# A router that reads the raw residual sum and routes each tile by itself, a weight load held back, and token copies on two engines

## What was changed

The raw residual sum is turned and fed to the router. `a2_col` is multiplied into the router's weights once; the shift becomes a bias by one matmul; the reciprocal root is applied to the logits. ScalarE makes the normalised rows for the store to DRAM. Routing runs tile by tile, and counting too. The load of expert 5 waits for the first four gathers. The copies of expert 0's turned tokens are divided between ScalarE and VectorE, in two banks. The last mixing matmuls are in a different order.

```diff
 sync
             sp.wait_ge(x2_ready, 2 * T)
+            for b in range(XG):
+                sp.wait_ge(gathered[b], 16)
             load_expert(sp, 5)
 scalar
-            def norm2(t):
...
-                link(act.activation(row, x_sb[:, t, :], ACT.Square, accum_out=stat[:, 2, t:t + 1]))
...
-                act.dma_start(xn_rows[t * P:(t + 1) * P, :], row).then_inc(xn2_stored[t % 2], 16)
-            def h2_out(t):
...
+            def x2_turned_out(t):
                 act.wait_ge(xn2_turned, t + 1)
+                act.copy(y_cat[:, KC // 2:KC, t * P:(t + 1) * P], ps[:, 5, :].rearrange("p (k n) -> p k n", k=KC // 2)
+                         ).then_inc(h2_act, 1)
+            def normed2(t):
+                act.wait_ge(x2_rstd, t + 1)
+                link(act.activation(xn2[:, t % 2], x_sb[:, t, :].rearrange("p (n k) -> p k n", k=KC), ACT.Copy,
+                                    scale=stat[:, 7, t:t + 1]))
+                act.dma_start(xn_rows[t * P:(t + 1) * P, :], xn2[:, t % 2].rearrange("p k n -> p (k n)")
+                              ).then_inc(xn2_stored[t % 2], 16)
+            square2(0)
+            square2(1)
+            x2_turned_out(0)
+            normed2(0)
+            x2_turned_out(1)
+            normed2(1)
+            square2(2)
+            x2_turned_out(2)
+            normed2(2)
+            square2(3)
+            x2_turned_out(3)
+            normed2(3)
...
-            turn_out(xt[:, 0], 0, xg_turned, 1, xt_ready)
+            act.wait_ge(xg_turned, 1)
+            for k in range(KC // 2, KC):
+                last = act.activation(xt[:, 0, k, :], ps[:, 5, (k - KC // 2) * SLOTS:(k - KC // 2 + 1) * SLOTS], ACT.Identity,
+                                      bias=mod_col[:, 0, k:k + 1], scale=a2_col[:, k:k + 1])
+            last.then_inc(xt_ready, 1)
 vector
+            link(dve.tensor_tensor(shifted, w_router[:], mod_col[:, 0, :].unsqueeze(2).to_broadcast([P, KC, NR]), ALU.mult))
+            link(dve.reduce_sum(w_shift, shifted.rearrange("p k n -> p n k"), AX_X))
+            dve.tensor_tensor(w_router[:], w_router[:], a2_col[:].unsqueeze(2).to_broadcast([P, KC, NR]), ALU.mult
+                              ).then_inc(a2_ready, 1)
...
+            def route_tile(t):
                 dve.wait_ge(logits_done, t + 1)
...
+                dve.scalar_tensor_tensor(logits[:, t, :], ps[:, 6, 0:NR], stat[:, 7, t:t + 1], b_router[:],
+                                         ALU.mult, ALU.add).then_inc(logits_ready, 1)
...
+                dve.tensor_tensor(hot16[:, t, :], hot_t[:, 0, :], hot_t[:, 1, :], ALU.add).then_inc(hot_ready, 1)
+                dve.wait_ge(hot_ready, t + 1)
+            dve.wait_ge(router_bias, 1)
+            link(dve.tensor_tensor(b_router[:], b_router[:], ps[:, 6, 0:NR], ALU.add))
             residual(0)
             residual(1)
...
+            x2_turned_in(0)
+            route_tile(0)
+            x2_turned_in(1)
             residual(2)
+            route_tile(1)
+            x2_turned_in(2)
+            route_tile(2)
             residual(3)
+            x2_turned_in(3)
+            route_tile(3)
+            dve.sem_inc(diff_ready, T)
...
+            dve.wait_ge(xg_turned, 1)
+            for k in range(KC // 2):
+                last = dve.tensor_scalar(xt[:, 0, k, :], ps[:, 0, k * SLOTS:(k + 1) * SLOTS],
+                                         a2_col[:, k:k + 1], mod_col[:, 0, k:k + 1], ALU.mult, ALU.add)
+            last.then_inc(h2_dve, 1)
 tensor
             for t in range(2):
                 for h in range(2):
                     mix(t, h, 0)
-            pe.wait_ge(router_packed, 1)
+            pe.wait_ge(a2_ready, 2)
+            pe.matmul(ps[:, 6, 0:NR], ones[:], w_shift, start=True, stop=True, skip_group_check=True
+                      ).then_inc(router_bias, 1)
             mix_all(2, 0)
-            turn_xn2(0)
+            turn_x2(0)
             mix_all(2, 1)
+            pe.wait_ge(router_bias, 1)
             route(0)
-            turn_xn2(1)
+            turn_x2(1)
             mix_all(3, 0)
             route(1)
-            turn_xn2(2)
-            mix_all(3, 1)
+            count(0)
+            turn_x2(2)
+            pe.wait_ge(x2_ready, 4)
+            mix(3, 1, 1)
             route(2)
-            turn_xn2(3)
+            mix(3, 1, 0)
+            count(1)
+            turn_x2(3)
+            count(2)
             route(3)
```

More of the change, by code:

```diff
@@ L138, in build_block @@
         ln_root = ring_at(o + 7680, S)[0:2 * 32]
+        w_shift = ring_at(o + 6144, NR)
         xn2 = ring_at(o + 8192, 2 * D).rearrange("p (b k n) -> p b k n", b=2, k=KC)
@@ L157, in build_block @@
         group_mean = ring_at(4 * SLOT_W + 11040, 32)
+        hot16 = centre[:, 0:T * NE // 2].bitcast(F16).rearrange("p (t e) -> p t e", t=T)
+        expert_k = centre[:, 64:64 + 2 * T].rearrange("p (k t) -> p k t", k=2)
+        e_diff = centre[:, 72:72 + T]
+        neg_max = centre[:, 76:76 + T]
+        tile_tmp = conv_c[:].rearrange("p i n -> p (i n)")
+        coarse8, top_c, fine_s, top_f = (tile_tmp[:, 8 * j:8 * j + 8] for j in range(4))
+        top_ci, top_fi = (tile_tmp[:, 8 * j:8 * j + 8].bitcast(U32) for j in range(4, 6))
+        grp_hot = tile_tmp[:, 48:48 + G]
+        fine_m = tile_tmp[:, 56:56 + NE].rearrange("p (g e) -> p g e", g=G)
+        hot_t = tile_tmp[:, 88:88 + 2 * NE].rearrange("p (k e) -> p k e", k=2)
         xg = work[:, 0:XG * D].rearrange("p (b k n) -> p b k n", b=XG, k=KC)
@@ L166, in rt @@
             return a if dt == F32 else a.bitcast(dt)
-        coarse8 = rt(T * 8).rearrange("p (t n) -> p t n", t=T)
-        top_c = rt(T * 8).rearrange("p (t n) -> p t n", t=T)
-        top_ci = rt(T * 8, U32).rearrange("p (t n) -> p t n", t=T)
         c_exp = rt(T * 8).rearrange("p (t n) -> p t n", t=T)
-        neg_max = rt(T)
         p_grp = rt(T)
         grp = rt(T)
[L174 to L178, removed]
         gate_k = rt(2 * T).rearrange("p (k t) -> p k t", k=2)
-        expert_k = rt(2 * T).rearrange("p (k t) -> p k t", k=2)
-        e_diff = rt(T)
-        hot0 = rt(T * NE).rearrange("p (t e) -> p t e", t=T)
         hot1 = rt(T * NE).rearrange("p (t e) -> p t e", t=T)
         place = rt(T * (NE + 1)).rearrange("p (t e) -> p t e", t=T)
-        hot16 = rt(T * NE // 2, F16).rearrange("p (t e) -> p t e", t=T)
         row_vals = rt(T * NE, F16).rearrange("p (t e v) -> p t e v", t=T, v=2)
@@ L276, in build_block @@
         x2_root = sem("x2_root")
-        xn2_ready = sem("xn2_ready")
+        x2_rstd = sem("x2_rstd")
+        router_bias = sem("router_bias")
         xn2_stored = [sem(f"xn2_stored{b}") for b in range(2)]
@@ L284, in build_block @@
         logits_ready = sem("logits_ready")
-        neg_max_ready = sem("neg_max_ready")
         c_exp_ready = sem("c_exp_ready")
@@ L512, in _ @@
             link(pool.memset(xg, 0.0))
-            pool.wait_ge(logits_done, T)
-            link(pool.memset(xg_x, 0.0))
             def gather(e, b, r, wait_buffer):
@@ L537, in _ @@
                 gather(e, e % XG, e % ROWS, e >= XG)
+            link(pool.memset(xg_x, 0.0))
             pool.sem_inc(ov_free, 1)
@@ L678, in _, with square2 @@
                                scale=conv_c[:, i, TAPS + 1:TAPS + 2]).then_inc(conv_out, 1)
-            def norm2(t):
-                row = xn2[:, t % 2].rearrange("p k n -> p (k n)")
+            def square2(t):
                 act.wait_ge(x2_ready, 2 * t + 2)
@@ L685, in norm2 @@
                     act.wait_ge(xn2_stored[t % 2], 16)
-                    act.wait_ge(xn2_turned, t - 1)
-                link(act.activation(row, x_sb[:, t, :], ACT.Square, accum_out=stat[:, 2, t:t + 1]))
+                link(act.activation(xn2[:, t % 2].rearrange("p k n -> p (k n)"), x_sb[:, t, :], ACT.Square,
+                                    accum_out=stat[:, 2, t:t + 1]))
                 act.activation(stat[:, 3, t:t + 1], stat[:, 2, t:t + 1], ACT.Sqrt, bias=eps_col[:],
                                scale=1.0 / D).then_inc(x2_root, 1)
-                act.wait_ge(xn2_ready, t + 1)
-                act.dma_start(xn_rows[t * P:(t + 1) * P, :], row).then_inc(xn2_stored[t % 2], 16)
-            def h2_out(t):
+            def x2_turned_out(t):
                 act.wait_ge(xn2_turned, t + 1)
[L695 to L710, removed]
+                act.copy(y_cat[:, KC // 2:KC, t * P:(t + 1) * P], ps[:, 5, :].rearrange("p (k n) -> p k n", k=KC // 2)
[18 more added lines that the diff above has]
+            normed2(3)
+            act.wait_ge(diff_ready, T)
             for t in range(T):
@@ L713, in _ @@
                                accum_out=p_grp[:, t:t + 1]).then_inc(c_exp_ready, 1)
-            act.wait_ge(diff_ready, 1)
             act.activation(e_diff, e_diff, ACT.Exp).then_inc(diff_exp, 1)
             act.wait_ge(gt2_spread, 1)
+            act.wait_ge(logits_done, T)
             act.copy(gt2_exp, ps[:, 0, :]).then_inc(gt2_ready, 1)
@@ L923, in _ @@
```

(117 more changed lines are left out.)

## The computation

```python
x = x + gt1[:, None, :] * mix
h = modulate(rms_norm(x, g_ffn), sh2, sc2)          # rms_norm(x, g) * (1 + sc2) + sh2
coarse_p = softmax(t @ w_coarse + b_coarse)         # t = h as rows, 4 groups
grp, p_grp = argmax(coarse_p), max(coarse_p)
fine_logits = einsum("td,gde->tge", t, w_fine) + b_fine   # 8 experts per group
fine_sel = fine_logits of the chosen group
top_v, top_i = top_k(softmax(fine_sel), 2); top_v = top_v / sum(top_v)
for e in range(32):
    hid = silu(t @ w_gate[e]) * (t @ w_up[e])
    y = y + gates[:, e:e + 1] * (hid @ w_down[e])
x = x + gt2[:, None, :] * y
```

## Baseline

| what | value |
|---|---|
| time, median of 3 | 566.63 us |
| the profiled execution's own time | 563.55 us |
| its span | 561.8 us |
| PE busy | 460.2 us (82%) |
| DVE busy | 235.0 us (42%) |
| ACT busy | 155.3 us (28%) |
| HBM read and written | 154.94 MB and 12.85 MB |
| granted clock, 248 to 252 us and 252 to 256 us | 0.98 and 0.50 |
| granted clock, 276 to 280 us and 280 to 300 us | 0.61 and 1.00 |
| DMA share, 264 to 268 us and 280 to 300 us | 0.00 and 0.81 |

### Profiler output for the unedited kernel

How to read it: one execution, slowest core, us unless ns; L and a number is a source line. 1 busy time by engine, 2 the same in 40 slices (tenths; PEclk the granted TensorE clock), 3 DMA queues, 4 the chain that set the end, 5 groups by cost and what they waited for, 6 DMA issues and landing times. The chain is left out here.

```text
span 561.8 us, 7444 instructions
## 1 busy us (share of the span) xinstructions
PE 460.2 (82%) x2589; PEld 235.7 (42%) x2589; DVE 235.0 (42%) x469; ACT 155.3 (28%) x413; POOL 84.0 (15%) x109
## 2 busy tenths in 40 slices
PE   0859999999999999974689899269999998878800
PEld 0324443443335344653355455135555555445400
DVE  2120998599796425246322222112222222201147
ACT  5121000111400432223443343014443343233013
POOL 7000000000000000020322233102332323121100
PEclk9989999999999999995599899779999999889965
DMA  8999675374209971006279999989999999999365
GB/s 330 420 382 378 268 287 186 144 300 150 76 5 409 416 292 76 37 14 248 56 256 362 364 379 394 394 340 366 363 381 382 376 391 376 380 401 407 124 240 223
DMA packets 39388, 159.71 MB, mean 284 GB/s; under 512 B 7390, under 2 KB 8926, under 8 KB 28062
## 3 DMA queue, kind: packets, MB, share of 16 engines
q1 hardware_dynamic: 30688, 147.60, 68.4%
q0 software_dynamic: 5408, 8.43, 4.7%
q10 hardware_dynamic: 3230, 2.88, 1.5%
HBM read 154.94 MB, written 12.85 MB: 299 GB/s over the span
## 5 line engine op out<-in xcount | busy, mean ns | idle before, releaser
L1374 PE MATMUL ps<-ring,work 128*64 128x256 f32 x1056 | 130.4, 401 | 15.9 <-DMA ring<-in_w_up 10.2
L724 ACT ACTIVATE work<-ps,mod_col,a_col 128x64 f32<-128x64 f32 x264 | 81.4, 417 | 109.4 <-PE ps L1366 109.4
L1374 PEld LDWEIGHTS ps<-ring,work 128*64 128x64 f32 x1056 | 80.3, 144 | 54.0 <-issue 15.2
L1188 PE MATMUL ps<-ring 128*128 128x512 f32 x192 | 87.7, 614 | 2.8 <-DMA ring<-in_w_in 2.8
L821 DVE SCALAR_TENSOR_TENSOR work<-ring,conv_c,work 128x512 f32<-128x512 f32 x120 | 83.4, 746 | 1.2
L1032 DVE TENSOR_TENSOR work<-work,ps 128x128 f32<-128x128 f32 x33 | 9.5, 289 | 153.0 <-ACT work L730 153.0
L1386 PE MATMUL ps<-ring,work 128*64 128x512 f32 x264 | 65.0, 604 | 2.3 <-DVE work L1036 1.2
L1188 PEld LDWEIGHTS ps<-ring 128*128 128x128 f32 x192 | 36.9, 196 | 52.8 <-issue 47.6
L530 POOL DMA_INDIRECT y_rows<-work x32 | 34.4, 1074 | 152.3 <-DVE work L1041 150.0
L1277 PE MATMUL ps<-work 128*128 128x512 f32 x128 | 56.1, 594 | 0.0
L1134 PE MATMUL ps<-ring 128*32 128x512 f32 x192 | 25.2, 634 | 17.6 <-DMA ring<-in_w_ada 17.6
(11 more groups left out here) (178 smaller groups left out, 306.3 us busy)
## 6 DMA issues: line engine op xcount, KB each, us to landing
ring<-in_w_gate SPq DMA_DIRECT2D x32, 1024.0 KB, 18.9
ring<-in_w_up SPq DMA_DIRECT2D x32, 1024.0 KB, 23.2
ring<-in_w_down SPq DMA_DIRECT2D x32, 1024.0 KB, 20.3
ring<-in_w_ada SPq DMA_DIRECT2D x24, 1024.0 KB, 9.6
ring<-in_w_in SPq DMA_DIRECT2D x4, 2048.0 KB, 21.8
work<-in_w_out SPq DMA_DIRECT2D x1, 4096.0 KB, 13.2
ring<-y_rows SPq DMA_DIRECT2D x8, 512.0 KB, 7.2
x_sb<-in_x SPq DMA_DIRECT2D x4, 512.0 KB, 6.9
```

Source lines behind the costliest of these rows:

```text
L724: last = act.activation(dst[:, k, :], ps[:, bank, k * SLOTS:(k + 1) * SLOTS], ACT.Identity, bias=mod_col[:, 0, k:k + 1], scale=a2_col[:, k ...
L1188: last = pe.matmul(ps[:, bank, :], w[:, k, part], h_t[:, k, :], start=(k == 0), stop=(k == KC - 1))
L1374: last = pe.matmul(ps[SLOTS * j:SLOTS * (j + 1), bank, 0:2 * P].rearrange("p (g f) -> p g f", g=2), src[:, k, :], w[:, :, k, j * P:(j + 1) ...
```

## Measured

Faster: a run takes 0.9% less time than it did.

The changed kernel took 560.80 us, the median of 4 runs (560.23 to 562.21), against 566.24 us (4 runs, 565.23 to 566.81): ratio 0.991, 95% interval 0.9885 to 0.9934, 5.4 us less. On a second chip it took 561.27 against 565.46 us (0.9924, 0.9896 to 0.9952), 4.2 us less. 560.80 us is the lower edge of the range that was forecast. One edit of the change isn't named above: GpSimd's clearing of the spare buffer `xg_x`, which waited for the logits and stood before the gathers, now follows the first gathers.

What follows compares the result with a forecast made beforehand. Full DMA engines tie the end to the first reload, set by the serial chain from last residual through routing and first gather. Stalls against shorter router, routing and copies summed to 2.5 to 4.3 us earlier: 563.4 us, range 560.8 to 566.3.

Steps and rivals of the forecast that it cites:

- The end moves with the reload of the first slot, for the DMA engines are full, so 3.2 us less: Expert stretch: DMA share 1.02 at 377 GB/s, so the end moves with the first reload, issued at 283.10; 563.4 us predicted.
- Waiting for the bias costs about 2 us: Mixing of tile 2: VectorE's first residual waits for a bias matmul behind tiles 0 and 1; about 2 us of stall.
- The last residual ends near 253.2, the router's matmul starts near 255.6, at full or half clock: Before routing: residual ends near 253.2 (was 248.33), matmul starts near 255.6 (was 254.97), ends 257.5 to 259.2.
- Routing one tile takes 3.1 us: Routing to the one-hot: 14 small operations of 0.2 to 0.25 us, about 3.1 us instead of 5.7.
- The divided copies give 1.2 us: Expert 0's copies, half of the 4.83 us group, are shared by two engines and give 1.2 us.
- The router brings the rest: Last residual to one-hot: residual to router matmul 2.4 us instead of 6.6, one-hot at 260.8 to 262.5 instead of 264.27.
- The held load (expert 5's weights, loaded only after the first four gathers) lands in idle time and may take back half a microsecond: About when the first reload starts: the load lands in otherwise idle time and may take back half a microsecond.
- The sum is 2.5 to 4.3 us: Whole serial chain up to the first reload: all costs and savings together make it 2.5 to 4.3 us earlier.

## Looking back

### Why the time fell, and where the prediction was right and wrong

The prediction was 563.4 us, 3.2 less; the change brought 5.4 us on one chip and 4.2 us on another. The main cause is a shorter way from the first gather to the second reload of a weight slot (from there on the DMA engines are full and the end follows), and the part of the change that does it is the division of expert 0's token copies between ScalarE and VectorE. The kernel before with only that division, and the clearing of a spare buffer moved, took 561.15 us against 565.57 (ratio 0.9912, 0.9879 to 0.9945), by the medians as much as the whole change (0.9924, 0.9896 to 0.9952). With the whole change except the division it took 563.98 us (0.9962, 0.9931 to 0.9994). That puts the division at 2 to 4.4 us, the larger number with the moved clearing in it. In the traces, from the first gather to the second reload took 20.7 to 21.2 us in all four with the division and an undisturbed first gather, 24.4 us in the second trace of the kernel before and 24.5 us in the changed kernel without the division. An unusually quick execution of the kernel before (563.55 us) had 21.8 us without it.

- *The end moves with the reload of the first slot, for the DMA engines are full, so 3.2 us less.* Nearly right: in the first traces that reload was 3.4 us earlier. In ten traces the time from the second reload to the reading back of the experts' rows was 246.7 to 249.5 us. What failed is the word first: between first and second reload lay 6.85 us in some executions and 8.4 us or more in others. A delay of 8 us put ahead of the gathers raised the median by 11.2 us.
- *Waiting for the bias costs about 2 us.* Right where the clock held: TensorE stood for 1.81 us and mixed tile 2 in 7.13 us. In a second trace of the changed kernel it stood as long and then mixed in 8.83 us, at a granted clock of 0.84 and 0.74, so the wait cost 3.5 us there. The forecast had no term for that.
- *The last residual ends near 253.2, the router's matmul starts near 255.6, at full or half clock.* Right: 253.13, 255.22, half clock (3.60 us).
- *Routing one tile takes 3.1 us.* Right: 2.9 us from the first operation on the logits to the one-hot.
- *The divided copies give 1.2 us.* Right on the copies (1.29 us for 2.4), wrong on their worth. This is the term that was mis-sized: 4.4 us by the medians when made alone, 0.5 us of it from the moved clearing, which the forecast had not priced at all, and some 2 us when taken out of the whole change. In the traces, beside the usual execution of the kernel before, expert 0's matmuls fell from 6.25 to 5.45 us and expert 1's from 4.83 to 3.67, with the granted clock at 1.00 where it had been 0.64. The forecast priced the copies and took the matmuls after them as fixed.
- *The router brings the rest.* Seen in the traces, undecided by the times. Counted from the end of mixing tiles 0 and 1 (the start of the bias matmul; with the old router the start of tile 0's turning less the 7.0 us of mixing before it), the first gather was 52.7 us later in three traces with the new router and 54.4 us in the second trace of the changed kernel, against 54.8 us with the old router and the clearing moved: a gain of 2.1 us, or of 0.4 us when the clock falls after the bias wait. By the times, the kernel with everything but the new router had 0.9953 against 0.9924 with it, about 1.6 us; but with neither the router nor the held load it was 0.9912. The intervals overlap in both comparisons. The new router also needs the held load: with the load not held the gain was gone (564.87 us against 565.61).
- *The held load (expert 5's weights, loaded only after the first four gathers) lands in idle time and may take back half a microsecond.* Wrong on the idle time: in the changed kernel the load was issued at 273.37, the first reload at 279.66, and the last third of the held load landed near 285.4, with a DMA share of 1.05 from 276 to 280 us; so nearly 6 us of it ran beside the first reload. In two pairs of traces that differ in the hold alone, the rest from the second reload on was 0.5 and 0.9 us longer with it. Its purpose was underrated too: with the new router the storing of the last rows ends so late that the load would run beside the first gathers, which then take 8.1 us instead of 4.0. With the old router the load had been over before the gathers began, and there holding it brought nothing: 0.9953 held, 0.9912 not held, with intervals that overlap. A cost of up to 2 us there would hide what the router gains; nothing run here separates the two.
- *The sum is 2.5 to 4.3 us.* From the times that the forecast gives for the one-hot, with 0.25 us for the second one-hot and 1.2 us for the copies, it comes to 2.7 to 4.4 us. This slip is small beside the mis-sized term.

What stays open is why, with the divided copies, the clock is back at the upper level earlier and stays there in expert 1. All four traces with divided copies and neither a slowed nor a delayed gather show the short matmuls (5.2 to 5.5 us, then 3.7). The copies on one engine, the usual execution before, the slowed gathers and the delay show longer ones (6.1 to 6.5 us, then 4.8 or more). But one execution of the kernel before had the short ones too, 5.40 and 3.67 us, and in the one trace in which idle matmuls kept TensorE busy in the pause, the clock stayed at 0.50. The mean granted clock of whole runs doesn't single the division out either: 0.917 over 65 runs of the kernel before and 0.926 over ten of the changed one, but 0.922 over seven runs with the division and the moved clearing alone, and 0.921 over ten with everything but the division. So the connection is seen, its mechanism isn't shown, and how often the kernel before runs like its quick execution isn't known. The Trainium skill, "TensorE: Matmul & The Clock Gate", section "What's actually happening", says that the point at which the clock rises varies between runs of one kernel. The two traces of the kernel before agree: 0.61 against 0.50 in 276 to 280 us.

### What to carry to other kernels

Where a ring of buffers feeds a stream that fills the DMA engines, the end follows the first reloads; shorten what lies between the first data and those, and price the matmuls behind a copy at the clock they get, not at a fixed time. Trace the kernel before twice when executions spread by more than the gain looked for: the first trace was of an unusually quick one. A part that moves work earlier can need another to keep a load out of its way, so test the parts alone: here a small one brought, within the noise, as much as all together.

### What the runs showed of the hardware

A clearing on GpSimd slowed a small copy on VectorE. Timeline of the kernel before:

```profile
258.69 0.95 POOL L514 MEMSET work<- 128x1024 f32 x1 [8.00 <-PE ps L1297]
258.87 0.09 DVE L969 MEMSET work<- 128x32 f32 x1
258.99 0.68 DVE L970 COPY work<-logits 128x16 f32<-128x16 f32 x1
```

and of the kernel with the old router, the clearing moved and the load not held:

```profile
257.86 0.17 DVE L973 COPY work<-logits 128x16 f32<-128x16 f32 x1
```

The copy ends when GpSimd's clearing does, 0.51 us late, on the path to the first gather. In the second trace of the kernel before it took 0.68 us again. The Trainium skill, "SBUF — State Buffer", section "Who interferes with whom", has VectorE copies in a two-port mode and GpSimd contend for one pair of ports that one of them holds for its whole instruction. The trace agrees with 0.68 against 0.17 us; in which mode the copy ran, no run here shows.

TensorE's clock can fall after a short stop. Timeline of the changed kernel, second trace, and two of its stretches:

```profile
213.85 8.83 PE L1284 MATMUL ps<-work 128*128 128x512 f32 x16 [1.81 <-DVE x_sb L949]
...
212.00:216.00 4.00, 2.19 (x5) 1.07 (x5) 3.72 (x7) 0.84 (x1) 0.00 (x0) 0.84 0.00 0
216.00:220.00 4.00, 4.00 (x8) 1.59 (x8) 1.77 (x4) 3.23 (x7) 0.00 (x0) 0.74 0.00 0
```

After 1.81 us without work the granted clock was 0.84 and then 0.74 here, 0.80 and 0.77 in the kernel with the 8 us delay, and 1.00 in the other three traces that have this stop.
